# Gated linear attention: samples finished and tiles rounded head by head, opening reordered, sample products padded

**Profiler page.** The page is one execution under the profiler, slowest core; times in us unless marked ns, Lnnn a source line. Parts: engine busy times, 40 slices in busy tenths (PEclk is TensorE's granted clock), DMA queues, the critical chain, the costliest instruction groups (busy, mean ns, idle before and its releaser), DMA issues.

```text
span 2845.8 us, 41717 instructions
## 1 busy us (share of the span) xinstructions
PE 2737.8 (96%) x16755; PEld 2488.3 (87%) x16755; DVE 1338.2 (47%) x2086; ACT 512.2 (18%) x825; POOL 879.8 (31%) x490
## 2 busy tenths in 40 slices
PE   5999989999999999999999999998999999999998
PEld 3899965557999999999998999944999999999998
DVE  4116778864544343433447023266355353444446
ACT  4100024441210100101013132144020101010100
POOL 2323245643133323333331332101222333333330
PEclk9999989999999999999999999989999999999999
DMA  8411168876123123223112123231311111111111
GB/s 322 126 38 45 58 214 279 286 240 221 45 89 104 61 104 104 68 81 104 38 52 89 54 89 97 78 104 56 112 45 38 52 37 52 43 53 44 44 44 60
DMA packets 208151, 275.32 MB, mean 97 GB/s; under 512 B 10758, under 2 KB 152729, under 8 KB 201100
## 3 DMA queue, kind: packets, MB, share of 16 engines
q1 hardware_dynamic: 204844, 255.93, 27.5%
q10 hardware_dynamic: 3024, 16.88, 1.5%
q0 software_dynamic: 144, 0.52, 0.0%
HBM read 245.27 MB, written 28.04 MB: 96 GB/s over the span
## 4 chain that ended last, share of the span: by engine, by line
PE 88%; DVE 7%; ACT 2%; issue 2%; DMA 1%; SPq 0%; POOL 0%; DVEq 0%; ACTq 0%
PE ps L880 69%; PE ps L910 4%; PE ps L866 2%; PE ps L1034 1%; PE ps L1190 1%; DVE xT L1906 1%; PE ps L1215 1%; DVE sc L2036 1%; PE ps L1342 1%; PE ps L1331 1%; PE ps L1370 1%; PE ps L941 1%; PE ps L1349 1%; PE ps L1379 1%; DMA ada_late<-in_w_ada_dram 1%
## 5 line engine op out<-in xcount | busy, mean ns | idle before, releaser
L769 POOL CAST whi<-stage 128x1024 fp32r<-128x1024 f32 x192 | 205.1, 1068 | 1743.5 <-PE ps L880 1272.1
L880 PE MATMUL ps<-hh,whi 128*128 128x344 f32 x2784 | 597.6, 323 | 6.4 <-issue 2.7
L880 PE MATMUL ps<-hl,whi 128*128 128x344 f32 x2784 | 591.9, 321 | 0.0
L880 PE MATMUL ps<-hh,wlo 128*128 128x344 f32 x2784 | 587.9, 319 | 0.0
L770 POOL TENSOR_TENSOR wlo<-stage,whi 128x1024 fp32r<-128x1024 f32 x192 | 514.5, 2680 | 15.4
L880 PEld LDWEIGHTS ps<-hh,whi 128*128 128x128 f32 x2784 | 466.4, 188 | 27.1 <-issue 27.0
L880 PEld LDWEIGHTS ps<-hl,whi 128*128 128x128 f32 x2784 | 471.9, 189 | 0.0
L880 PEld LDWEIGHTS ps<-hh,wlo 128*128 128x128 f32 x2784 | 464.2, 188 | 0.0
L880 PE MATMUL ps<-hid_hi,whi 128*128 128x344 f32 x1536 | 330.4, 323 | 10.7 <-DVE xT L1906 10.7
L1927 DVE TENSOR_TENSOR tmp<-tmp 128x1032 f32<-128x1032 f32 x64 | 81.4, 1271 | 539.0 <-ACT tmp L1534 539.0
L880 PE MATMUL ps<-hid_lo,whi 128*128 128x344 f32 x1536 | 326.2, 320 | 0.0
(11 more groups left out here) (353 smaller groups left out, 2521.2 us busy)
## 6 DMA issues: line engine op xcount, KB each, us to landing
stage<-in_w_ff_dram SPq DMA_DIRECT2D x128, 512.0 KB, 4.0
kpages<-in_cache_k_dram SPq DMA_DIRECT2D x128, 256.0 KB, 3.8
vpages<-in_cache_v_dram SPq DMA_DIRECT2D x128, 256.0 KB, 3.9
ada_late<-in_w_ada_dram SPq DMA_DIRECT2D x32, 1024.0 KB, 5.3
stage<-in_w_in_even_dram SPq DMA_DIRECT2D x25, 512.0 KB, 3.8
stage<-in_w_in_odd_dram SPq DMA_DIRECT2D x25, 512.0 KB, 3.8
xstore<-xT ACTq DMA_DIRECT2D x2, 4128.0 KB, 11.7
xT<-xstore SPq DMA_DIRECT2D x2, 4128.0 KB, 12.7
```

What stands on the lines that cost most here:

```text
L769: link(pool.tensor_copy(whi[:, u.c % 4, :], stage[:, u.c % 2, :]))
L880: last = pe.matmul(ps[:, 3 * t.par + c, 0:CH], w, x[:, c * CH:(c + 1) * CH], start=(k == 0 and q == 0), stop=(k == n - 1 and q == 2))
```

**Starting point.**

| what | value |
|---|---|
| time, median of 3 runs | 2844.33 us (2840.51 to 2844.8) |
| the profiled execution | 2847.5 us, span 2845.8 us, mean granted clock 0.981 |
| PE busy | 2737.8 us (96%) |
| DVE, ACT, POOL busy | 1338.2, 512.2, 879.8 us (47%, 18%, 31%) |
| granted clock, 1835 to 1850, 1850 to 1860, 1860 to 1870 us | 0.77, 0.50, see below |
| granted clock in each ten us from 1870 to 1970 | 1.00 |
| granted clock, 1970 to 1980, 1980 to 1990, 1990 to 2000 us | 0.99, 0.50, 1.00 |
| DVE's low tiles (L2480 x8) | 1985.89 to 1995.86 us |
| read-back of xT issued | 1995.93 us; such a read-back takes 12.7 us to landing |

**Reference program.**

```python
b = jnp.cumsum(g, axis=2)                      # g: log gates, in chunks of 64 tokens
q_e, k_e = q * jnp.exp(b), k * jnp.exp(-b)
k_d = k * jnp.exp(b_last - b)
a = jnp.where(causal, einsum('bnihk,bnjhk->bnhij', q_e, k_e), 0.0)
o_intra = einsum('bnhij,bnjhv->bnihv', a, v)
def step(s, xs):                               # over the chunks; a sample has one token and its own s0
    o_c = einsum('bihk,bhkv->bihv', q_c, s)
    s = d_c[..., None] * s + einsum('bjhk,bjhv->bhkv', k_c, v_c)
    return s, o_c
o = rms_norm(o_intra + o_inter, g_o) * jax.nn.silu(r)
x = x + gate * (o.reshape(B, L, VV) @ w_out)   # then the MLP
```

**Patch.** The operands of the samples' products get 128 rows and 128 output columns, zeros outside the 8 that count (GpSimd clears them). Each head's sample outputs are normalised on ScalarE, turned on PE and gated on VectorE during the next head's steps. ScalarE rounds a head's two tiles to hh in the next head's steps 4 and 5; the output projection takes the tiles in the order 4, 5, 0, 1, 2, 3, 6, 7, and the last head's samples are turned between its first two tiles. At the opening the last value tile is turned into another pair of PSUM banks, the decayed queries and keys of head 0 are made two value tiles earlier, and the copy of kvnat is shared by ScalarE and VectorE.

```diff
-        kmask = at("kmask", [NS, NS, P], F32, C0 + 16384)
-        qmask = at("qmask", [P, 2, NS, NS], F32, C0 + 20480)
-        kvnat = at("kvnat", [NS, NG * DK + D], F32, C0 + 20992)
+        kmask = at("kmask", [P, NS, P], F32, C0 + 16384)
+        kvnat = at("kvnat", [P, NG * DK + D], F32, C0 + 20480)
+        qmask = at("qmask", [P, 2, NS * NS + P], F32, C0 + 26624)
...
+        Y_ORDER = (tuple(range(KT)), (4, 5, 0, 1, 2, 3, 6, 7))
+        Y_HI = ((1, 2, 3, 4, 6, 7, 8, 9), (1, 2, 3, 4, 5, 6, 9, 9))
...  # GpSimd
+                        pool.wait_ge(acc_done, used_at[U_IN[1] + 24])
+                        pool.memset(kmask[:, :, :], 0.0).then_inc(heads_or_pad_made, 1)
+                        pool.memset(kvnat[:, :], 0.0).then_inc(heads_or_pad_made, 1)
+                        pool.memset(qmask[:, :, :], 0.0).then_inc(heads_or_pad_made, 1)
...  # TensorE
+            def samples_turned(h):
+                pe.wait_ge(s_kept, h + 1)
+                for e in (2 * h, 2 * h + 1):
+                    last = turn(ps[:, 7, DV + NS * e:DV + NS * (e + 1)], osn[:, e * P:(e + 1) * P])
+                last.then_inc(s_turned, 1)
...
-            to_tokens(V(20))
+            to_tokens(V(20), 4)
...
-                    pe.wait_ge(s_kept, h)
-                pe.matmul(ps[0:NS, 7, 0:DV], qmask[:, h % 2, b, :], sst[:, h % 2, b, :], start=(b == 0), stop=(b == NS - 1)
+                    pe.wait_ge(y_s, h)
+                pe.matmul(ps[:, 7, 0:DV], qmask[:, h % 2, NS * b:NS * b + P], sst[:, h % 2, b, :], start=(b == 0), stop=(b == NS - 1)
...
+            pe.wait_ge(nat_kept, 20)
             for i in range(12):
-                last = turn(ps[0:NS, 3 + i // 4, (i % 4) * P:(i % 4 + 1) * P],
+                last = turn(ps[0:NS, (7, 2, 3)[i // 4], (i % 4) * P:(i % 4 + 1) * P],
...
             decayed(1)
             pe.wait_ge(nat_kept, 21)
-            pe.wait_ge(s_kv, 1)
             outer(0)
...
-                if m:
-                    sample_read(m - 1)
+                if b == 1 and h:
+                    samples_turned(h - 1)
+                else:
+                    if b == 2 and h:
+                        sample_read(m - 2)
+                    if m:
+                        sample_read(m - 1)
             turned(NM - 1)
             sample_read(NM - 1)
-            pe.wait_ge(s_scaled, 1)
-            for k in range(KT):
-                last = turn(ps[:, 6, NS * k:NS * (k + 1)], osn[:, k * P:(k + 1) * P])
-            last.then_inc(s_turned, 1)
+            pe.wait_ge(gb_state, 2 * NM)
             out_proj(1)
...  # ScalarE
+            def sample_scaled(h):
+                act.wait_ge(s_out, NS * (h + 1))
+                o, r = osn[:, h * DV:(h + 1) * DV], ss8[:, h:h + 1]
+                link(act.activation(o, ps[0:NS, 7, 0:DV], ACT.Square, accum_out=r))
+                link(act.activation(r, r, ACT.Ln, bias=eps[0:NS, 0:1], scale=1.0 / DV))
+                link(act.activation(r, r, ACT.Exp, scale=-0.5))
+                act.activation(o, ps[0:NS, 7, 0:DV], ACT.Copy, scale=r).then_inc(s_kept, 1)
...
+            act.activation(kvnat[0:NS, NG * DK:NG * DK + D], ps[0:NS, 2:4, :].rearrange("p a n -> p (a n)"), ACT.Copy
+                           ).then_inc(s_kv, 1)
             keys(1)
             for m in range(NM):
+                if b == 1 and h:
+                    sample_scaled(h - 1)
                 squared(m)
...
+                if h and b in (4, 5):
+                    if b == 4:
+                        act.wait_ge(g_trk, NB * h)
+                        act.wait_ge(y_s, h)
+                    rounded(2 * (h - 1) + b - 4)
...
-            rsqrt(ss8[:, :], ss8[:, :], DV, s_rs)
-            act.wait_ge(y_s, 1)
-            act.wait_ge(gla_stored, 16 * NG)
+            sample_scaled(NG - 1)
+            act.wait_ge(g_trk, NM)
+            for k in (KT - 2, KT - 1):
+                act.activation(hh[:, k, NS:T], qk1[:, k, NS:T], ACT.Copy).then_inc(y_hi, 1)
+            act.wait_ge(y_s, NG)
+            act.activation(hh[:, KT - 2:KT, 0:NS], qk1[:, KT - 2:KT, 0:NS], ACT.Copy).then_inc(y_hi, 1)
             act.wait_ge(g_stored, 16 * NG)
-            for k in range(KT):
-                act.activation(hh[:, k, :], qk1[:, k, :], ACT.Copy).then_inc(y_hi, 1)
...  # VectorE
                 if i == 5:
                     decay_diff(0)
-                if i == 6:
                     query_decayed(0)
                     key_decayed(0)
                     rest_decayed(0)
...
-            dve.tensor_copy(kvnat[:, :], ps[0:NS, 3:6, :].rearrange("p a n -> p (a n)")).then_inc(s_kv, 1)
-            dve.wait_ge(s_kv, 1)
-            sample_masks(0)
+            link(dve.tensor_copy(kvnat[0:NS, 0:NG * DK], ps[0:NS, 7, :]))
             masked(1)
             dve.wait_ge(dec_s_ready, 1)
             advanced(0)
+            sample_masks(0)
...
-            sq = kmask[:, :, :].rearrange("p a n -> p (a n)")
-            link(tt(sq, osn[:, :], osn[:, :], ALU.mult))
-            dve.tensor_reduce(ss8[:, :], sq.rearrange("p (h v) -> p h v", v=DV), X, ALU.add).then_inc(s_squares, 1)
-            tt(o3, o3, ss8[:, :].unsqueeze(2).to_broadcast([NS, NG, DV]), ALU.mult).then_inc(s_scaled, 1)
-            for k in range(KT):
+            def y_low(k):
+                dve.wait_ge(y_hi, KT + 1 + Y_HI[1][k])
                 tt(hl[:, k, :], qk1[:, k, :], hh[:, k, :].bitcast(F32), ALU.subtract).then_inc(y_ready, 1)
+            dve.wait_ge(s_outer, NS * NG)
+            y_low(4)
+            sample_gated(NG - 1)
+            y_low(5)
+            dve.wait_ge(gla_stored, 16 * NG)
+            for k in range(4):
+                y_low(k)
+            for k in (KT - 2, KT - 1):
+                y_low(k)
             out_proj(1)
```

More of the change, by code:

```diff
@@ L258, in build @@
         sst = at("sst", [P, 2, NS, DV], F32, C0)
-        kmask = at("kmask", [NS, NS, P], F32, C0 + 16384)
-        qmask = at("qmask", [P, 2, NS, NS], F32, C0 + 20480)
-        kvnat = at("kvnat", [NS, NG * DK + D], F32, C0 + 20992)
-        osn = at("osn", [NS, D], F32, C0 + 27136)
+        kmask = at("kmask", [P, NS, P], F32, C0 + 16384)
+        kvnat = at("kvnat", [P, NG * DK + D], F32, C0 + 20480)
+        qmask = at("qmask", [P, 2, NS * NS + P], F32, C0 + 26624)
+        osn = at("osn", [NS, D], F32, C0 + 28160)
         ynat = at("ynat", [P, NB, D], F32, F0)
@@ L326, in build @@
         lf_logs = sem("lf_logs")
-        heads_made = sem("heads_made")
+        heads_or_pad_made = sem("heads_or_pad_made")
         prep_pe = sem("prep_pe")
@@ L410, in build @@
         s_kept = sem("s_kept")
-        s_squares = sem("s_squares")
-        s_rs = sem("s_rs")
-        s_scaled = sem("s_scaled")
         gla_stored = sem("gla_stored")
@@ L753, in _ @@
                 select(headrow[:, :, :], ALU.not_equal, 1.0, -32 * j, [[-1, NH], [0, HD]], 1)
-            pool.sem_inc(heads_made, 1)
+            pool.sem_inc(heads_or_pad_made, 1)
             pool.wait_ge(small_loaded, 16 * SMALL)
@@ L900, in gemm_stacked, with gemm_pair @@
                 last.then_inc(acc_done, 1)
-            def gemm_pair(u, t, hi, hi_at, lo, lo_at, between=None):
+            def gemm_pair(u, t, hi, hi_at, lo, lo_at, between=None, order=range(KT)):
                 pe.wait_ge(w_split, u.plus(2).v)
@@ L910, in part @@
                     return pe.matmul(ps[:, 3 * ((t.c + j) % 2) + c, 0:CH], w, x[:, k, c * CH:(c + 1) * CH],
-                                     start=(k == 0 and first), stop=(k == KT - 1 and last))
-                for k in range(KT):
+                                     start=(k == order[0] and first), stop=(k == order[-1] and last))
+                for k in order:
                     pieces = [(c,) for c in range(3)] if len(hi_at[k]) == 3 else [(0, 1, 2)]
@@ L926, in gemm_pair @@
                                 last = part(k, j, c, whi, hl, False, True)
-                            if k == KT - 1:
+                            if k == order[-1]:
                                 last.then_inc(acc_done, 1)
@@ L950, in norm, with to_tokens @@
                     total(c, tmp[:, 1, :], False, True).then_inc(sq_summed, 1)
-            def to_tokens(i):
+            def to_tokens(i, bank=6):
                 pe.wait_ge(tmp_full, i.plus(1).v)
-                if i.c or i.L:
+                if bank != 6:
+                    all_read(pe, T_IN[1] + 24)
+                elif i.c or i.L:
                     pe.wait_ge(nat_kept, i.v)
                 for b in range(NB):
-                    last = turn(ps[:, 6 + b // 4, (b % 4) * P:(b % 4 + 1) * P],
+                    last = turn(ps[:, bank + b // 4, (b % 4) * P:(b % 4 + 1) * P],
                                 tmp[:, i.c % 2, NS + b * P:NS + (b + 1) * P])
@@ L994, in mlp, with between @@
                 down(V(NPAIR - 1), V(u0 + 62), V(t0 + 152))
-            def out_proj(l):
-                gemm_pair(V(U_OUT[l]), V(T_OUT[l]), y_hi, [[9 * l + k + 1 + (l == 0 and k > 3)] for k in range(KT)],
```

(82 more changed lines are left out.)

**Forecast.** The prediction took TensorE to bound the kernel, idling at the attention's opening and finish. It summed 6.5 (opening) + 2 (clock) + 7 (finish) - 4 (padding and turns) = 11.5 us less, so 2832.5 us, range 2824 to 2840.

**Effect.** The kernel now needs 0.84% less time.

The changed kernel takes 2817.19 us (median of four runs, 2814.28 to 2822.76) against 2842.42 us (2837.04 to 2844.8) for the kernel before, run beside it: a ratio of 0.9916, 95% interval 0.990 to 0.9932. That is 25.2 us less, a little over twice the 11.5 us of the forecast. The profiled execution has a span of 2820.4 us, 25.4 us less than before.

What follows compares the result with a forecast made beforehand.

Steps and rivals of the forecast that it cites:

- padding the samples' products to the full array: In the attention's steps: 128 weight columns take 0.63 us, not 0.53; 32 x 0.1 us and six turns together cost 4 us.
- the clock of TensorE in the opening: Half clock from about 1843 costs the first steps another 6 us; denser work and full arrays may save 2 us.
- The step that failed: In the sample read: with 128 weight columns like its neighbours it would take 0.63 us instead of 0.53.
- a third of the 6 us lost to half clock: First attention steps took 5.5, 6.8 and 5.1 us instead of 3.74; a third of the loss, 2 us, counted as gain.
- the full arrays: In the opening: denser work and full arrays may keep the clock up, counted at 2 us.
- The opening's own order: Before the second state product: earlier decays, other banks and shared copy start it at about 1845.5, not 1851.89; 6.5 us gained.
- The finish: Between the samples' last product and the projection: of about 9 us some 7 are kept.
- the read-back of xT behind the last low tile: In the projection: xT returns near 1990, then 12.7 us more, so it ends at 2003 rather than about 2001.
- near 1990: Time in us at which xT comes back, only behind the last low tile, in the finish.
- the way to the slower side: ScalarE's pieces delay squares and keys, 11.5 us more; waiting for xT costs 3 us of clock; near 2847, chance slower 0.03.
- ScalarE's new pieces: In the attention's steps: ScalarE idles about 2 us a step and takes new 1.1 to 1.7 us pieces nearly free.

**Why the prediction was wrong.**

The direction was right, the size was not: 11.5 us less was forecast, 25.2 us measured. The main cause is two terms that the prediction had wrong. It charged 4 us for padding the samples' products to the full array; the padding made each of the attention's steps shorter, and alone on the kernel before it saved 10.1 us. It counted 2 us for the clock of TensorE in the opening; the reordered opening kept that clock full, worth 6.9 us by the traces.

**The padding was given the wrong sign, the largest error (about 11 us).** The prediction said that loading 128 weight columns in place of 8 would add 0.1 us to each of 32 steps, with the new turns 4 us. The step fell from 3.74 to 3.46 us instead; over 27 steps and with the added turns that is 7.0 us. Padding alone on the old kernel gave 10.1 us (2832.93 against 2843.05 us, ratio 0.9960, 0.9946 to 0.9974); taking it out of the new kernel left 2829.79 us (ratio to before 0.9949, against 0.9916 with it). The step that failed is the price of a full product. It was taken as 0.63 us from the neighbours with 128 columns; but these stand behind a product of another shape, and their price holds the change of shape. Behind products of its own shape a full one takes 0.43 us, less than the narrow ones with 0.62 and 0.53. The 8-row product (8x128 weights) had 0.17 us in which the weight load waited, the 8-column one 0.33 us, and the two took 1.15 us a step. Padded, both have the 128x128 weights of the turns before them; their weights load without a wait and they take 0.86. A 128-column load is longer (0.19 us each against 0.09), but it lies under the matmul before it. The product itself did not get dearer: at its shortest it shows 0.37 us with 8 rows and 0.38 with 128. A full product behind one of 64 rows still waits 0.33 us for its load and takes 0.63 in the changed kernel. The Trainium skill's page "TensorEngine Tiling (Array Packing)", section "Key Properties", says that changing the tiling mode drains the engine; the waits of 0.17 to 0.43 us in front of the steps' products of another shape agree, the turns with 128x8 weights in the opening, which show no wait behind one with 128x128, do not, and the page gives no time for it. Whether padding the rows alone would have done is not shown.

With 64 rows in place of 128 for the 8-row product, put next to the state product that also has 64, undisturbed steps stayed at 3.45 us. That agrees with the change of shape as the cost but does not show it: there the product ran side by side with a half of the state product (started 0.01 us apart). The whole time of that run was 8 us worse than the changed kernel's; its last 28 steps lost 4.4 us by the trace, in steps where PE now waits for VectorE, and the rest is not explained.

**The clock was under-counted by about 5 us.** It was forecast that a third of the 6 us lost to half clock would be kept. All was: 1.00 from 1835 to 1870 us, and with the new opening alone, narrow products and all, the three steps behind the second state product took 10.54 us in place of 17.41 in the first trace. In the old opening PE waited 1.41 us (up to 1840.59), then 2.34 us before the scores, and the clock fell inside this second wait (1.00 from 1842 to 1843, 0.60 from 1843 to 1844); in the two other traces of the old opening it fell inside the same wait. The new opening has 1.20 us as its longest wait, and the clock did not fall. That the order keeps the clock up is shown by the run with the opening alone; that it does so by these waits is a reading, since no run changed a wait by itself. That it takes the full arrays is refuted: with narrow products in the new kernel it was 1.00 too. How much this is worth varies, since in the old kernel the clock came back 15 us behind the second state product in one execution and 9 us in another: the three steps then took 17.4 and 14.6 us.

**The opening's own order was right.** 6.5 us were forecast up to the second state product, 7.4 came (13.54 to 6.12 us). Opening and clock together, tried alone, gave 13 us (2832.96 against 2845.94 us, ratio 0.9960, 0.9947 to 0.9973).

**The finish was over-counted by about 4 us.** The prediction kept 7 of 9 us, with the read-back of xT behind the last low tile as the limit. The limit was the right one, but the last low tile came later than forecast: "near 1990" on the old time scale is 19.7 us behind the last state product of the table, and it came 22.4 us behind it (1947.78 to 1970.13). The last seven low tiles took 12.35 us: three of them 2.43, 2.06 and 3.42 us, because GpSimd now split the third and fourth weight tiles at the same time (until 1964.45), the other four 1.22. With that split held back until the low tiles were made, all took 1.22 to 1.23 us and the projection's third tile came 4.1 us sooner. The Trainium skill's page "SBUF — State Buffer", section "SBUF: two separate sides", calls the port pair that VectorE and GpSimd share an exclusive lock; this trace agrees in that one 1.22 us subtraction took 3.42 us beside a 3.26 us split that had begun 0.9 us before it. Up to the third tile 5.0 us were gained; PE had stood idle for 6.12 us in front of it, and its clock was at half until about 1989.3, which gave back about 2.3 us (half of the 4.7 us from 1984.62). That cost had been named only in the way to the slower side.

**ScalarE's new pieces were nearly free, as forecast.** Once in each later head a short and a long step (3.24 and 3.92 us) together take 0.25 us more than two plain ones; the moved sample read and the two added turns lie there. No other of the 27 steps is longer than 3.46 us.

Put right, the sum is 7.4 (opening) + 6.9 (clock, 17.41 less 10.54) + 0.7 (padding in those three steps, 10.54 less 9.83) + 7.0 (27 steps) + 5.0 - 2.3 (finish) = 24.7 us, against 25.2 measured. That it comes so close is in part luck: the terms are from one execution of each kernel, and in the other execution of the kernel before (14.6 us for the three steps) the clock term would have been 4.1 us. The finish's share is not shown apart in whole times: the kernel with everything but the padding (ratio 0.9949) and the one with the opening alone (0.9960) lie within each other's interval.

**What to carry to other kernels.**

Cost a small matmul from its start to the start of the next one, against a product that stands behind others of its own shape, and look at the idle time of the weight load before it: where neighbours alternate between shapes, zeros that give all of them the same shape can be cheaper than the small shape. Look for what keeps TensorE waiting before a fall of its clock: here an order without the long waits was worth 4 to 7 us of clock beside the 7.4 us of the opening itself. Before sizing VectorE's work by its old duration, check what GpSimd will be doing at its new time.

**What the runs showed that was not expected.**

Among products of 128x128 weights, a pair padded to that shape is faster than the pair with a sixteenth of its rows or columns, though it loads sixteen times the weights: it took 0.86 us in a step, the narrow pair 1.15. The clock's return after the old opening came 15 and 9 us behind the same product in two executions of the same kernel; the cause was not found. A VectorE subtraction of 128x1032 took 1.22 us alone and up to 3.42 us beside GpSimd's split of a weight tile.
